# A two-layer encoder with a mixture of experts: block 0's rows picked by TensorE, a router with fewer operations, and the gated product in halves

## The chip, the cores and the metric

The kernel runs on one core of a Trainium2 chip. The metric is the device time of one execution in microseconds. The engines go by the names of the profile: PE is TensorE (PEld its weight loads), DVE is VectorE, ACT is ScalarE, POOL is GpSimd, SP is SyncE, which here only issues DMAs.

## The reference

Two layers. Each has a mixer (attention and a convolution in layer 0, differential attention in layer 1) and then a mixture of experts, around which the change is made. 512 tokens of 1024 numbers, 4 groups of 8 experts, top-1 group, then the top 2 experts in it, hidden width 512:

```python
def _hier_moe(h, w_group, b_group, w_expert, b_expert, w1, w3, w2):
    xt = h.reshape(N, D)                      # h = rmsnorm(x) * norm_ffn, N = 512, D = 1024
    pg = softmax(xt @ w_group + b_group)
    g_val, g_idx = top_k(pg, 1)
    el = (xt @ w_expert + b_expert).reshape(N, MOE_GROUPS, MOE_PER_GROUP)
    el_g = el[arange(N), g_idx]
    e_val, e_idx = top_k(softmax(el_g), 2)
    gate = g_val[:, None] * e_val / sum(e_val, axis=-1, keepdims=True)
    expert_id = g_idx[:, None] * MOE_PER_GROUP + e_idx
    ...                                       # tokens sorted by expert, in padded blocks
    def expert_block(args):
        xblk, e = args
        return (silu(xblk @ w1[e]) * (xblk @ w3[e])) @ w2[e]
    yb = lax.map(expert_block, (xb, blk_e)).reshape(P, D)
    y = zeros((N, D)).at[buf_tok].add(yb * buf_w[:, None], mode='drop')
    return y.reshape(B, S, D)                 # x = x + y
```

## The kernel before

The residual X lies in SBUF as four tiles of 128 tokens by 1024 numbers. Each engine's program is written out by hand, in order, with semaphores between them; `l` is the layer.

**Router** (TensorE L777, ScalarE L1104, VectorE L1416, GpSimd L1626). TensorE makes the logits of the 4 groups and 32 experts (L573) from transposed rows of X; VectorE scales them by each row's 1/rms (L1442), adds the biases (L1443), takes the best group and its two best experts, and makes one-hot rows OH and Mb. TensorE counts with them: each assignment's rank within its expert (L788), the tokens of each expert (L792), and from the number of 32-slot blocks of each expert the block at which it begins (L795). From rank and begin, VectorE makes two one-hot tables of the 1024 assignments: `slotsel` (which of 32 slots) and `blksel` (which block). Their product, weighted by the token number (`blkt`) or by the gate weight (`blkv`), is formed by TensorE in 64 small matmuls each (L800, L806) and gives for each block the 32 tokens, each four times over as quarter rows (idxI, tg column 0), and their gate weights (tg column 1). In the same time ScalarE (tiles 0 to 2) and GpSimd (tile 3, L1631) write X times 1/rms to HN, and ScalarE's queue stores HN to hn_dram (L1114). The end of these stores is s_hnst.

**Experts** (TensorE L809, ScalarE L1130, VectorE L1531). Tokens of one expert are in blocks of 32; there are 45 blocks in layer 0 and 50 in layer 1, and each expert has at least one. A block takes its rows from hn_dram by an indirect DMA that GpSimd issues (gather, L1640, into one of two buffers xg); blocks 0 to 3 are gathered before the loop. ScalarE copies them to xs (L1138, L1152), TensorE transposes xs (L815), VectorE multiplies by the norm's gain to xT (L1536). In a block, TensorE does in order: the product with w1 and w3 (L855, 64 matmuls in four column groups); the first two token sums of the block before (L824); the transpose of the next block's rows, first part (L815); the transposes of the gated product hh (L869); the next block's rows, second part; the product with w2 (L876, 32 matmuls); the other two token sums. Beside it ScalarE makes sgate (Silu, L1141), VectorE hh (L1550), ScalarE hT (L1143), yhi and xs, and VectorE adds the token sums to X, four adds of 128x512 after the first two sums and four after the other two (L1543).

**Weights.** SP issues w1, w3 and w2 of each expert, 2 MB each, into a ring of ten slots (L442). The first nine pieces are loaded while the mixer's end and the router run: one of them waits for s_hnst (L518), the tenth for the router's last table, s_gate (L525). Then `refill(e)` (L532) waits for w2 of expert e - 4 and w1, w3 of expert e - 3 to have been used by their last block before it issues the pieces of expert e:

```python
if e > 3:
    sp.wait_ge(s_g2[l], down)
    if e < NE - 1:
        load_piece(l, e, 0)
sp.wait_ge(s_g1[l], up)
```

All pieces go through one queue, in order.

## Time and profile before

| | us |
|---|---|
| median of 3 runs (1541.41 to 1545.32) | 1543.44 |
| the profiled execution | 1543.24 |
| its span, first to last instruction | 1541.4 |
| PE busy in it | 1310.4 (85%) |
| DVE busy | 904.5 (59%) |
| ACT busy | 543.1 (35%) |
| POOL busy | 403.1 (26%) |
| bytes moved by DMA | 455.65 MB, mean 296 GB/s |

A profile is one execution. Its first part gives the busy time of each engine; its second cuts the span into 40 equal slices (38.5 us each) and shows for each how busy an engine was, which clock TensorE was granted, and what the DMA engines moved. The chain of waits goes back from the last instruction to what released it, step by step. In rows of instructions in order of time, the two numbers are the start and the length in us; a bracket tells how long the engine stood idle before it and what released it. A row of SP that stands for several DMA issues begins with the first and ends with the last. Matmuls overlap, so a row of several gives the stretch from the first start to the last end.

### The profile page before, as it was taken

Reading aid. Unit: us, or ns where it says so; the run is one execution under the profiler, and the core shown is the slowest. Engines: PE = TensorE matmul, PEld = TensorE weight load, DVE = VectorE, ACT = ScalarE, POOL = GpSimd, SP = SyncE. Lnnn points to the kernel's source line nnn. Section 1 sums busy time; section 2 is a strip of 40 time slices with the busy share of each in tenths; the row PEclk is TensorE's granted clock in tenths of the full one; section 3 lists DMA queues with packets and bytes.
Section 4 is the critical chain, followed back from the end, with each engine's and each line's share of the span. In section 5 each row is a group of like instructions: output and inputs, shape, how many; then the busy total and the mean of one; then the engine's idle time right before and its main releaser. Section 6 shows DMA issues by size and latency. Waiting matters only on the chain.

```text
span 1541.4 us, 40500 instructions
## 1 busy us (share of the span) xinstructions
PE 1310.4 (85%) x16222; PEld 854.8 (55%) x16223; DVE 904.5 (59%) x1746; ACT 543.1 (35%) x1026; POOL 403.1 (26%) x552
## 2 busy tenths in 40 slices
PE   7998995977777879996999999959989799977673
PEld 5875684544444545553888545845555455544342
DVE  5475636655555557775433576365776577655445
ACT  4516743322222223333322587222333233322222
POOL 4022302322223233332000133013333233323222
PEclk9999997988899999997999999978999899998897
DMA  4313047999999999995332210878599999999994
GB/s 174 111 57 144 1 192 282 390 425 430 427 428 427 427 428 427 429 426 241 106 109 83 77 37 13 327 273 354 227 424 431 425 391 375 427 426 427 427 427 170
DMA packets 60464, 455.65 MB, mean 296 GB/s; under 512 B 6340, under 2 KB 7936, under 8 KB 27056
## 3 DMA queue, kind: packets, MB, share of 16 engines
q1 hardware_dynamic: 53712, 439.01, 69.3%
q0 software_dynamic: 4896, 8.41, 1.5%
q10 hardware_dynamic: 1728, 6.29, 1.0%
q8 instruction: 108, 1.77, 0.4%
q14 instruction: 20, 0.16, 0.0%
HBM read 452.34 MB, written 6.32 MB: 298 GB/s over the span
## 4 chain that ended last, share of the span: by engine, by line
PE 66%; DMA 21%; DVE 5%; issue 4%; ACT 3%; SPq 1%; POOL 0%; DVEq 0%; POOLq 0%; ACTq 0%
PE bank L403 19%; PE bank L855 19%; DMA wu<-in_w 15%; PE bank L876 8%; PE bank L824 6%; DMA wd<-in_w 4%; PE bank L718 2%; PE bank L730 2%; PE bank L629 2%; PE bank L869 1%; ACT hT L1143 1%; PE bank L815 1%; PE bank L760 1%; PE bank L573 1%; PE bank L683 1%
## 5 line engine op out<-in xcount | busy, mean ns | idle before, releaser
L855 PE MATMUL bank<-wu,xT 128*32 128x256 f32 x6080 | 393.0, 415 | 111.3 <-DMA wu<-in_w 74.1
L1543 DVE TENSOR_TENSOR X<-bank,X 128x512 f32<-128x512 f32 x776 | 480.5, 681 | 5.8 <-PE bank L824 2.8
L855 PEld LDWEIGHTS bank<-wu,xT 128*32 128x32 f32 x6080 | 207.0, 119 | 267.8 <-issue 164.5
L1660 POOL TENSOR_SCALAR Sm<-CT,tgc 128x512 fp32r<-128x512 f32 x96 | 151.0, 1573 | 566.1 <-PE bank L824 566.1
L876 PE MATMUL bank<-wd,hT 128*32 128x256 f32 x3040 | 185.7, 384 | 21.3 <-ACT hT L1143 18.6
L1550 DVE TENSOR_TENSOR hh<-bank,sgate 64x256 f32<-64x256 f32 x95 | 40.4, 426 | 220.8 <-ACT sgate L1141 220.8
L368 DVE TENSOR_TENSOR wlo<-raw,whi 128x512 fp32r<-128x512 f32 (+1 forms) x112 | 76.2, 692 | 131.4 <-ACT whi L360 131.3
L876 PEld LDWEIGHTS bank<-wd,hT 128*32 128x32 f32 x3040 | 107.3, 110 | 71.8 <-issue 35.0
L1148 ACT ACTIVATE yhi<-bank,tgc 128x256 fp32r<-128x256 f32 x95 | 45.0, 473 | 275.7 <-PE bank L824 275.7
L1141 ACT ACTIVATE sgate<-bank 64x256 f32<-64x256 f32 x95 | 35.8, 376 | 289.8 <-PE bank L855 289.8
L1647 POOL DMA_INDIRECT xg<-hn_dram,icol x102 | 112.1, 1099 | 77.8 <-POOL icol L1644 77.8
L824 PE MATMUL bank<-yhi,Sm 32*128 32x256 f32 x1552 | 123.1, 331 | 7.6 <-DMA xg<-hn_dram,icol 5.0
L824 PEld LDWEIGHTS bank<-yhi,Sm 32*128 32x128 f32 x1552 | 75.9, 185 | 87.1 <-DVE X L1543 66.5
L1141 ACT ACT_TABLE_LOAD x95 | 121.9, 1283 | 1.6
L360 ACT ACTIVATE whi<-raw 128x512 fp32r<-128x512 f32 (+1 forms) x112 | 67.8, 615 | 152.1 <-PE bank L403 142.6
L1557 DVE SCALAR_TENSOR_TENSOR ylo<-bank,tgc,yhi 128x256 fp32r<-128x256 f32 x95 | 46.0, 484 | 126.4 <-ACT yhi L1148 126.4
L824 PE MATMUL bank<-ylo,Sm 32*128 32x256 f32 x1552 | 102.8, 278 | 0.0
L403 PE MATMUL bank<-whi,hi 128*128 128x512 f32 x224 | 89.6, 400 | 1.4 <-DVE lo L1194 1.4
L403 PE MATMUL bank<-whi,lo 128*128 128x512 f32 x224 | 87.4, 390 | 0.0
L403 PE MATMUL bank<-wlo,hi 128*128 128x512 f32 x224 | 87.3, 390 | 0.0
L403 PE MATMUL bank<-hi,whi 128*128 128x512 f32 x208 | 81.1, 390 | 0.9 <-DVE lo L1194 0.9
L403 PE MATMUL bank<-hi,wlo 128*128 128x512 f32 x208 | 81.0, 389 | 0.0
(228 smaller groups left out, 1675.2 us busy)
## 6 DMA issues: line engine op xcount, KB each, us to landing
wu<-in_w SPq DMA_DIRECT2D x124, 2048.0 KB, 29.4
wd<-in_w SPq DMA_DIRECT2D x64, 2048.0 KB, 28.4
raw<-in_od_w_in SPq DMA_DIRECT2D x12, 1024.0 KB, 5.1
wu<-in_w SPq DMA_DIRECT2D x8, 1024.0 KB, 29.3
raw<-in_ev_w_in SPq DMA_DIRECT2D x6, 1024.0 KB, 5.1
raw<-in_ev_w_out SPq DMA_DIRECT2D x4, 1024.0 KB, 7.9
hn_dram<-HN ACTq DMA_DIRECT2D x8, 512.0 KB, 5.8
raw<-in_od_w_out SPq DMA_DIRECT2D x4, 1024.0 KB, 10.0
```

The costliest lines, as they stand in the source:

```text
L360: act.activation(chunked(whi[:, u % 4, 0:w], G, False), chunked(raw[:, c % 2, k % 4, 0:w], G, True), ACT.Copy).then_inc(s_uhi, 1)
L368: dve.tensor_tensor(chunked(wlo[:, u % 4, 0:w], G, False), chunked(raw[:, c % 2, k % 4, 0:w], G, True), chunked(whi[:, u % 4, 0:w].bitcast ...
L403: last = pe.matmul(b, lhsT, rhs, start=(k == 0 and n == 0), stop=(k == KD - 1 and n == 2))
L824: last = pe.matmul(B[bank + q][:, t % 2 * DQ:t % 2 * DQ + DQ], Sm[q * SLOT:q * SLOT + SLOT, t * P:t * P + P], part[q * SLOT:q * SLOT + SLO ...
L855: last = pe.matmul(B[1][q * SLOT:q * SLOT + SLOT, 0:HH], xT[:, k, :], WU[slot_of(e, q // 2)][:, k, q % 2 * HH:q % 2 * HH + HH], start=k == ...
L876: last = pe.matmul(B[3][q * SLOT:q * SLOT + SLOT, 0:DQ], hT[:, k, :], WD[slot_of(e, 2)][:, k, q * DQ:q * DQ + DQ], start=k == 0, stop=k == ...
L1141: act.activation(sgate[2 * SLOT:P, :], B[1][0:2 * SLOT, 0:HH], ACT.Silu).then_inc(s_sg[l], 1)
L1148: act.activation(yhi[:, :], B[3][:, 0:DQ], ACT.Copy, scale=tgc[:, 1:2]).then_inc(s_yev[l], 1)
L1543: dve.tensor_tensor(xq, B[bank + q][:, :].rearrange("p (t c) -> p t c", t=2), xq, ALU.add).then_inc(signal, 1)
L1557: dve.scalar_tensor_tensor(out=ylo[:, :], in0=B[3][:, 0:DQ], scalar=tgc[:, 1:2], in1=yhi[:, :].bitcast(F32), op0=ALU.mult, op1=ALU.subtrac ...
L1647: pool.indirect_dma_start(out=xg[:, odd, :], out_offset=None, in_=hn_dram[l].rearrange("t (q c) -> (t q) c", q=NQ), in_offset=bass.Indirec ...
L1660: pool.tensor_scalar(Sm[:, :], iotaT, tgc[:, 0:1], None, ALU.is_equal).then_inc(s_sel1[l], 1)
```

## The change

It does four things.

1. Block 0's rows are no longer gathered from hn_dram. VectorE makes `sel0`, a table of 512 tokens by 32 slots that holds a row's 1/rms where the token is in block 0; TensorE multiplies it with X itself, 16 matmuls of 128x256, into B[7], and ScalarE copies that to xs. X is read with a step of eight elements, the order in which HN was written. Gathers begin with block 1, which has its own column of the index table as offsets. TensorE transposes block 0's rows between the two table selections.
2. The router has fewer operations: group and expert logits lie 40 wide (4 empty groups at -3e38), so scaling and bias are one operation for each tile, read from PSUM; products and reductions over four tiles become one; the two experts are not sorted; block counts come from one accumulating operation; the block table comes straight from PSUM; the token and gate weights are put on slotsel (32 wide) instead of blksel (68 wide).
3. ScalarE writes all four tiles of normalised rows, tiles 0 and 1 to a new place (HNA), which do not wait for the logits; 1/rms itself is started after two of four transposed tiles. GpSimd writes none. ScalarE's two Exp move ahead of its wait for s_hnst.
4. In a block, sgate, hh, the transposes of hh, hT and the product with w2 are done in two halves with a semaphore each.

Besides, pairs of semaphores are merged, and three tables move to other places in SBUF. The parameter tile grows by 72 columns. The diff, cut to its core:

```diff
@@ TensorE, router
                 pe.wait_ge(s_nb, l + 1)
                 pe.matmul(B[4][:, 0:NE + 1], nbb[:, :], cbf[0:NE, 2, 0:NE + 1], start=True, stop=True).then_inc(s_cnt, 1)
 
-                pe.wait_ge(s_sel, l + 1)
+                pe.wait_ge(s_sel, 3 * l + 1)
+                for t in range(TT):
+                    row = X[:, t, :].rearrange("t (p k) -> t k p", k=KD)
+                    for q in range(NQ):
+                        last = pe.matmul(B[7][q * SLOT:q * SLOT + SLOT, 0:DQ].rearrange("s (a p) -> s a p", a=2), sel0[:, t, :], row[:, 2 * q:2 * q + 2, :],
+                                         start=t == 0, stop=t == TT - 1)
+                last.then_inc(s_idx, 1)
+
+                pe.wait_ge(s_sel, 3 * l + 2)
                 for j in range(8):
                     for q in range(NQ):
-                        last = pe.matmul(B[5][q * SLOT:q * SLOT + SLOT, 0:NBLK + 4], slotsel[:, j, :], blkt[:, j, :], start=j == 0, stop=j == 7)
+                        last = pe.matmul(B[5][q * SLOT:q * SLOT + SLOT, 0:NBLK + 4], slott[:, j, :], blksel[:, j, :], start=j == 0, stop=j == 7)
                 last.then_inc(s_idx, 1)
 
-                pe.wait_ge(s_vsel, l + 1)
+                pe.wait_ge(s_xcp[l], 3)
+                for a in range(2):
+                    last = pe.transpose(B[0][:, a * P:a * P + P], xs[:, a * P:a * P + P], ident)
+                last.then_inc(s_xtr[l], 1)
+
+                pe.wait_ge(s_sel, 3 * l + 3)
                 for j in range(8):
                     for q in range(NQ):
-                        last = pe.matmul(B[6][q * SLOT:q * SLOT + SLOT, 0:NBLK + 4], slotsel[:, j, :], blkv[:, j, :], start=j == 0, stop=j == 7)
-                last.then_inc(s_vidx, 1)
+                        last = pe.matmul(B[6][q * SLOT:q * SLOT + SLOT, 0:NBLK + 4], slotv[:, j, :], blksel[:, j, :], start=j == 0, stop=j == 7)
+                last.then_inc(s_idx, 1)
@@ TensorE, a block
                         token_sums(1)
-                        pe.wait_ge(s_xcp[l], b + 4)
-                        row_transposes((0,))
-                        pe.wait_ge(s_tabs, l + 1)
-                        pe.wait_ge(s_h[l], b + 1)
                         for a in range(2):
-                            last = pe.transpose(B[2][:, 2 * a * SLOT:2 * (a + 1) * SLOT], hh[:, a * P:a * P + P], ident[0:2 * SLOT, 0:2 * SLOT])
-                        last.then_inc(s_htr[l], 1)
-                        row_transposes((1,)).then_inc(s_xtr[l], 1)
+                            pe.wait_ge(*((s_tabs, l + 1), (s_ct, 16))[a])
+                            pe.wait_ge((s_h, s_h2)[a][l], b + 1)
+                            pe.transpose(hh_t[a], hh[:, a * P:a * P + P], ident[0:2 * SLOT, 0:2 * SLOT]
+                                         ).then_inc(s_htr[l], 1)
+                            if a == 0:
+                                pe.wait_ge(s_xcp[l], b + 4)
+                            last = row_transposes((a,))
+                        last.then_inc(s_xtr[l], 1)
                         wait_piece(2)
-                        pe.wait_ge(s_hT[l], b + 1)
-                        for k in range(FK):
-                            for q in range(NQ):
-                                last = pe.matmul(B[3][q * SLOT:q * SLOT + SLOT, 0:DQ], hT[:, k, :], WD[slot_of(e, 2)][:, k, q * DQ:q * DQ + DQ],
-                                                 start=k == 0, stop=k == FK - 1)
+                        for a in range(2):
+                            pe.wait_ge((s_hT, s_hT2)[a][l], b + 1)
+                            for c in range(2):
+                                k = 2 * c + a
+                                for q in range(NQ):
+                                    last = pe.matmul(B[3][q * SLOT:q * SLOT + SLOT, 0:DQ], hT[:, k, :], WD[slot_of(e, 2)][:, k, q * DQ:q * DQ + DQ],
+                                                     start=a == 0 and c == 0, stop=a == 1 and c == 1)
@@ ScalarE, router
-                for t in range(TT - 1):
-                    act.activation(HN[:, t, :].rearrange("q (k p) -> q k p", k=KD), X[:, t, :].rearrange("q (p k) -> q k p", k=KD),
+                act.wait_ge(s_rstd, l + 1)
+                for t in range(TT):
+                    if t == 2:
+                        act.wait_ge(s_lgps, l + 1)
+                    act.activation(norm_rows(t).rearrange("q (k p) -> q k p", k=KD), X[:, t, :].rearrange("q (p k) -> q k p", k=KD),
                                    ACT.Copy, scale=stats[:, 8 + t:9 + t]).then_inc(s_hn, 1)
                     if t >= 1:
                         store_rows(t - 1)
...
                 act.wait_ge(s_hnst, 16 * TT * (l + 1))
+                act.wait_ge(s_idx, 3 * l + 1)
+                act.activation(xs[:, :], B[7][:, 0:DQ], ACT.Copy).then_inc(s_xcp[l], 1)
                 act.activation(yhi[:, :], CT[:, 0:DQ], ACT.Copy, scale=0.0).then_inc(s_yev[l], 1)
@@ ScalarE, a block
-                    act.activation(sgate[2 * SLOT:P, :], B[1][0:2 * SLOT, 0:HH], ACT.Silu).then_inc(s_sg[l], 1)
-                    act.wait_ge(s_htr[l], b + 1)
-                    act.activation(hT[:, :, :].rearrange("p (c a) s -> p a c s", c=2), B[2][:, 0:FK * SLOT].rearrange("p (a c s) -> p a c s", a=2, c=2),
-                                   ACT.Copy).then_inc(s_hT[l], 1)
+                    for a in range(2):
+                        act.activation(sgate[2 * SLOT:P, a * P:a * P + P], B[1][0:2 * SLOT, 0:HH].rearrange("q (p a) -> q a p", a=2)[:, a, :], ACT.Silu
+                                       ).then_inc(s_sg[l], 1)
+                    for a in range(2):
+                        act.wait_ge(s_htr[l], 2 * b + a + 1)
+                        act.activation(hT[:, :, :].rearrange("p (c a) s -> p a c s", c=2)[:, a, :, :],
+                                       hh_t[a].rearrange("p (c s) -> p c s", c=2), ACT.Copy).then_inc((s_hT, s_hT2)[a][l], 1)
@@ VectorE, router
-                link(dve.tensor_tensor(lg[:, :, :], lgp, bcast(stats[:, 8:12], NG + NE), ALU.mult))
-                link(dve.tensor_tensor(lg[:, :, :], lg[:, :, :], br, ALU.add))
-                link(dve.tensor_copy(g8[:, :, 0:NG], lg[:, :, 0:NG]))
+                for t in range(TT):
+                    (link if t == TT - 1 else count)(dve.scalar_tensor_tensor(out=lg[:, t, :], in0=B[first + t][:, 0:NL], scalar=stats[:, 8 + t:9 + t],
+                                                                              in1=br, op0=ALU.mult, op1=ALU.add))
...
-                link(dve.tensor_copy(nbk[:, 0:1], B[3][0:NE, 0:1]))
-                link(dve.tensor_tensor(nbk[:, 1:1 + NTHR], nbk[:, 0:1].broadcast_to([NE, NTHR]), cst("thr")[0:NE, :], ALU.is_gt))
-                link(dve.tensor_reduce(nbk[:, NTHR + 1:NTHR + 2], nbk[:, 1:1 + NTHR], AX, ALU.add))
-                link(dve.tensor_scalar(nbk[:, NTHR + 2:NTHR + 3], nbk[:, NTHR + 1:NTHR + 2], 1.0, None, ALU.add))
+                link(dve.tensor_scalar(nbk[:, 1:1 + NTHR], cst("thr")[0:NE, :], B[3][0:NE, 0:1], 1.0, ALU.is_lt, ALU.add,
+                                       accum_out=nbk[:, NTHR + 2:NTHR + 3]))
...
+                count(dve.scalar_tensor_tensor(out=rk[:, 5, :].rearrange("p (t j) -> p t j", j=2), in0=rk[:, 3, :].rearrange("p (t j) -> p t j", j=2),
+                                               scalar=0.0, in1=bcast(stats[:, 8:12], 2), op0=ALU.is_equal, op1=ALU.mult))
...
+                link(dve.tensor_tensor(sel8[:, :, :, :].rearrange("p t j s -> p (t j) s"), slotsel[:, :, :], bcast(rk[:, 5, :], SLOT), ALU.mult))
+                dve.tensor_tensor(sel0[:, :, :], sel8[:, :, 0, :], sel8[:, :, 1, :], ALU.add).then_inc(s_sel, 1)
+                count(dve.tensor_tensor(slott[:, :, :], slotsel[:, :, :], bcast(cst("tokg"), SLOT), ALU.mult))
@@ VectorE, a block
-                    dve.wait_ge(s_sg[l], b + 1)
-                    dve.tensor_tensor(hh[:, :].rearrange("q (a p) -> q a p", a=2), B[1][2 * SLOT:P, 0:HH].rearrange("q (p a) -> q a p", a=2),
-                                      sgate[2 * SLOT:P, :].rearrange("q (p a) -> q a p", a=2), ALU.mult).then_inc(s_h[l], 1)
+                    for a in range(2):
+                        dve.wait_ge(s_sg[l], 2 * b + a + 1)
+                        dve.tensor_tensor(hh[:, a * P:a * P + P], B[1][2 * SLOT:P, 0:HH].rearrange("q (p a) -> q a p", a=2)[:, a, :],
+                                          sgate[2 * SLOT:P, a * P:a * P + P], ALU.mult).then_inc((s_h, s_h2)[a][l], 1)
                     dve.wait_ge(s_sum[l], b + 1)
                     add_sums(0, s_add[l])
@@ GpSimd
-                pool.wait_ge(s_lgps, l + 1)
-                pool.wait_ge(s_rstd, 2 * l + 1)
-                pool.tensor_scalar(HN[:, TT - 1, :].rearrange("q (k p) -> q k p", k=KD), X[:, TT - 1, :].rearrange("q (p k) -> q k p", k=KD),
-                                   stats[:, 8 + TT - 1:8 + TT], None, ALU.mult).then_inc(s_rstd, 1)
...
-                gather(0, 0)
-                gather(1, 1)
+                pool.wait_ge(s_xcp[l], 2)
+                rows_of(idxI[:, 1:2], 1)
                 pool.wait_ge(s_bktfin, 32)
                 pool.wait_ge(s_gate, 2 * l + 2)
```

## Rows read from the trace of the kernel before

**Rows 1.** The page's second part: what DMA moved in 40 slices.

```profile
GB/s 174 111 57 144 1 192 282 390 425 430 427 428 427 427 428 427 429 426 241 106 109 83 77 37 13 327 273 354 227 424 431 425 391 375 427 426 427 427 427 170
```

**Rows 2.** 10 us windows: PE, PEld, DVE, ACT, POOL busy, PEclk, DMA share, GB/s.

```profile
260.00:270.00 10.00, 4.74 (x130) 3.87 (x130) 4.35 (x21) 2.60 (x6) 4.12 (x5) 0.50 0.77 256
1100.00:1110.00 10.00, 9.40 (x157) 5.92 (x160) 8.10 (x15) 3.08 (x6) 3.01 (x4) 1.00 0.01 2
1270.00:1280.00 10.00, 9.69 (x176) 5.90 (x172) 6.82 (x14) 3.61 (x7) 3.69 (x5) 1.00 0.45 152
```

**Rows 3.** The chain of waits in order of time: start, length, what.

```profile
260.92 2.09 PE bank L800 x64
...
270.66 5.85 PE bank L855 x64
...
1044.75 6.21 PE bank L855 x64
...
1111.50 3.60 PE bank L855 x64
...
1154.58 5.35 PE bank L855 x64
...
1271.08 3.60 PE bank L855 x64
...
1481.52 33.20 DMA wd<-in_w
```

**Rows 4.** SP's DMA issues in order of time, both layers.

```profile
259.86 0.37 SPq L449 DMA_DIRECT2D wd<-in_w  x1
268.69 8.24 SPq L447 DMA_DIRECT2D wu<-in_w  x2
...
1070.80 44.68 SPq L447 DMA_DIRECT2D wu<-in_w  x2
...
1238.36 36.71 SPq L447 DMA_DIRECT2D wu<-in_w  x2
```

**Rows 5.** The router of layer 0 in order of time: start, length, engine, line.

```profile
246.04 3.84 POOL L1631 TENSOR_SCALAR HN<-X,stats 128x1024 f32<-128x1024 f32 x1 [1.00 <-PE bank L573]
246.32 1.98 DVE L1443 TENSOR_TENSOR lg<-lg,PR 128x144 f32<-128x144 f32 x1
...
250.77 0.55 DVE L1459 TENSOR_REDUCE elg<-elw 128x8 f32<-128x32 f32 x4
...
256.27 0.21 DVE L1487 CAST nbb<-nbk 32x128 bf16<-32x128 f32 x1
...
257.10 0.28 DVE L1493 TENSOR_TENSOR thrm<-rk,CT 128x120 f32<-128x120 f32 x1
...
258.19 0.42 DVE L1497 TENSOR_REDUCE rk<-pk 128x8 f32<-128x256 f32 x1
...
259.87 0.42 ACT L1123 ACTIVATE yhi<-CT 128x256 fp32r<-128x256 f32 x1 [7.65 <-DMA hn_dram<-HN]
...
260.14 0.72 DVE L1503 TENSOR_TENSOR blkt<-blksel,CT 128x544 f32<-128x544 f32 x1
```

**Rows 6.** One block of layer 0 in order of time.

```profile
608.54 0.38 ACT L1141 ACTIVATE sgate<-bank 64x256 f32<-64x256 f32 x1 [1.39 <-PE bank L855]
...
609.40 2.48 DVE L1543 TENSOR_TENSOR X<-bank,X 128x512 f32<-128x512 f32 x4
...
610.28 1.93 PE L876 MATMUL bank<-wd,hT 128*32 128x256 f32 x32 [0.20 <-ACT hT L1143]
...
612.84 3.66 PE L855 MATMUL bank<-wu,xT 128*32 128x256 f32 x64
```

**Rows 7.** ScalarE by line and form: count, busy us and mean ns, idle before.

```profile
L1141 ACT ACT_TABLE_LOAD x95 | 121.9, 1283 | 1.6
...
L919 ACT ACTIVATE HN<-X 128x1024 f32<-128x1024 f32 x12 | 12.6, 1051 | 17.1 <-DVE X L1543 13.2 <-DMA X<-in_x 3.7
L1116 ACT ACTIVATE HN<-X,stats 128x1024 f32<-128x1024 f32 x6 | 12.4, 2123 | 8.6 <-PE bank L573 8.6
```

200 lines of the change are left out of this document (93 added, 107 removed).

## The prediction

> **What bounds the kernel now.** I read the page's slices first: the row of GB/s stands at 425 to 430 from the ninth slice to the eighteenth and again late in the span, with a dip between [rows 1]. Those are the two expert phases, in which the weights of 32 experts stream through a ring of ten pieces. So I then asked, with windows, where the DMA engines pause inside these phases: a saved microsecond ends up in the span only if it shortens a pause. There are three places. In layer 0 the share is 0.77 while the router ends [rows 2]; after about 280 us it doesn't fall until the last piece. In layer 1 it is 0.01 in the window at 1100 and 0.45 in the one at 1270 [rows 2]. The queue's own rows say why [rows 4]: SP, which issues all pieces, stands still for most of 44.68 us from 1070.80 and of 36.71 us from 1238.36, until TensorE has done the last block of an expert with many blocks and frees a slot. The chain of waits, third, shows those stretches as blocks on TensorE back to back (nine starts from 1044.75 to 1111.50, eight intervals; fourteen from 1154.58 to 1271.08, thirteen intervals) and ends with a piece that waits 33.20 us in a full DMA queue [rows 3]. So three rates matter: the router, until the first block has left its slots; the block cycle in layer 1's two stretches of 8 and 13 intervals; and DMA elsewhere, which the change leaves alone. Last I read the router and one block in order of time [rows 5, 6].
>
> **Router up to the first selection.** Before, it runs from L1443 at 246.32 to the selection L800 at 260.92 [rows 3, 5]. Term by term:
> - L1443, 1.98 us for 144 columns, and the copy behind it go; four smaller operations replace the scaling ahead of them. A 128-column operation here takes 0.28 (L1493), so 40 columns pipelined cost a little over 0.1 each. Net -1.9.
> - four reductions of L1459 (0.55) and the four products ahead become one each of 128 columns at 0.28 [rows 5]: -0.5.
> - min, max and the second OH instruction go, and pk is one instead of two: -0.4. Three of the four steps that count blocks go, about 0.2 each by L1487: -0.6 (an accumulating form might give back 0.2).
> - thrm no longer waits for TensorE's round trip: L1487 to L1493 is 0.83 and becomes about 0.1 [rows 5]: -0.7.
> - blksel and blkt, 0.72 each by L1503, leave the path: -1.4. New on it are sel8 (256 columns, 0.46 from start to start by L1497), sel0 (0.3) and a small one: +0.85.
>
> Sum -4.65: the first selection starts at 256.3.
>
> Why L1443 costs 1.98 decides 1.7 of this. It starts 0.28 after GpSimd's 3.84 us scaling of HN [rows 5], which the change takes away. The Trainium skill ("SBUF — State Buffer", the section "SBUF: two separate sides") says that a VectorE operation with two SBUF inputs and a GpSimd operation that reads SBUF exclude each other; by that rule the 1.98 goes, and the trace agrees as far as it shows: L1443 reads lg and PR, both in SBUF, and its 1.98 lie inside the 3.84. If it were ScalarE's HN traffic instead, which stays, 1.7 of it would stay in each layer.
>
> **From the selection to the first block.** Before, L800 at 260.92 to L855 at 270.66 is 9.74 [rows 3]: selection, icol, gather, copy, transposes, loop entry. After, TensorE does in order: the row selection, 16 matmuls of 128x256; the index selection (2.0 by L800); two transposes (0.3); the gate selection (2.0); then the loop entry with its register reads, about 1.9 from the transposes to L855 now. The row selection isn't in the trace. From below it is a quarter of L855's 64 matmuls: 0.9 at full clock (3.60), 1.8 at half, which is the 0.50 that windows show here [rows 2, 3]. But it reads X with a step of eight elements, and ScalarE's HN pass with that step takes 2123 ns against 1051 for 1024 contiguous elements [rows 7], so from above twice 1.8, 3.6. I take 2.1, which is ScalarE's rate for four times 256 elements, as the matmul's own half-clock pace is nearly as slow. So 2.1 + 2.0 + 0.3 + 2.0 + 1.9 = 8.3, L855 starts at 264.6, and the start gains 6.1; bounds 4.4 (select 3.6 and a bit) to 6.5. Layer 1's router has the same rows, and I take 6.1 there too.
>
> A rule speaks against this step: the Trainium skill ("Advanced Engine Details and Errata", the section "SBUF Cachelines") has 16-byte lines, and a penalty where each access is to another line, as with a step of 32 bytes. ScalarE's ratio of two agrees; for TensorE no run here shows it yet. The page gives no price; by that ratio the selection is the 3.6 above, and each layer's start gains 1.5 less.
>
> What is moved with it: ScalarE now scales all four HN tiles (2.12 each), the first two without waiting for the logits, so its last store goes out some 0.8 earlier, and the stores' landing, now at 259.87 [rows 5], comes to about 259. ScalarE waits there and for the selection before it copies xs; behind that wait lie only the zeroing of yhi and ylo and block 1's copy. TensorE reaches the transposes at 260.4, so xs at 259.5 is in time, by about 1 us; without the earlier landing, by nothing. GpSimd loses a gather and an icol copy and issues block 1's gather about 3 us sooner, needed only in the middle of block 0. VectorE's wait for the indices has xT behind it; the indices are there 0.3 before the transposes end. SP gets s_gate about 5 us sooner than 268.69 [rows 4].
>
> **Clock in the first block.** It ran its 64 matmuls in 5.85 and 6.21 against 3.60 [rows 3], with the clock still at half. After, TensorE works almost without a break from 256.3 to 262.7 and rests 1.9 before L855, where before it was busy for 4.74 of the ten from 260 [rows 2]. I take it to be at full clock by then: another 2.2 and 2.6. If not, nothing.
>
> **Layer 0.** What counts is when DMA is busy without pause. From the issue at 259.86 to the third one from there (at the end of the 8.24 row, 276.5) 16.6 us pass [rows 4], in which two 2.1 MB pieces (4.9 each at 427 GB/s [rows 1]) and three gathers (0.3 each) move: 10.7. So 5.9 of pause can go, plus 0.8 for the earlier stores: 6.7 at most. The start plus clock offers 8.3, so **6.7**; with a cold clock 6.1. Faster blocks give nothing here.
>
> **Layer 1 and the halves.** The router gives 6.1 + 2.6 = 8.7. Then the cycle. In the row of a block, sgate starts at 608.54 (0.38), hh follows, VectorE adds 2.48 from 609.40, L876 starts at 610.28 and takes 1.9, the token sums 0.7, and the next L855 starts at 612.84 [rows 6]; a cycle is 8.02, the eight intervals less the first block's slow clock (66.75 - 2.6, over 8) [rows 3]. Halves let L876 start after the first hT half: sgate 0.28, hh 0.29, two transposes' worth, hT 0.22, some 0.4 earlier. But the sums then wait for VectorE's four adds, which end at 611.88; they start only when both hh halves are done, about as now. From there the sums need 0.65, so L855 starts at 612.53 where it did at 612.84. I take 0.3 a block; bounds 0 (added semaphores eat it) and 0.5 (L876's whole gain). 8 intervals give 2.4 before the first pause ends. After it the expert that starts at 1154.58 waits for a piece, so its shift is that of DMA, 11.1, and 13 more intervals give 3.9 until the second pause ends; that pause lasts about 5, so it can take it. Layer 1: 8.7 + 2.4 + 3.9 = **15.0**.
>
> The parameters grow by 72 columns (37 KB, at the first slice's 174 GB/s [rows 1]) ahead of the first weights: +0.2. The merged group-norm semaphores cost nothing, as nothing waits differently.
>
> **Sum.** 6.7 + 15.0 - 0.2 = 21.5. The profiled execution took 1543.24 (its span 1541.4, and 1.84 around it), the median is 1543.44: 1543.24 - 21.5 = 1521.7, say 1522. With the clock cold 1525.
>
> **Rivals.**
> - *Halves give nothing.* The adds speak for it: they bind 0.25 after L876 would end. Then 6.3 is missing: 1528. 0.17.
> - *The row selection pays for its step and L1443's time stays.* ScalarE's ratio speaks for the first, GpSimd's overlapping row against the second. 1.5 + 1.7 less at each start; layer 0 then gives 5.1, layer 1 11.8: 1526. If the step cost fourfold (7.2), layer 0 gives 3 and layer 1 10: 1530. 0.10 for both.
> - *The change doesn't do what it says:* block 0 still waits for the HN stores. At 259.87 it costs nothing; if they landed 3 later, the start gives 3.1 and layer 1 12, layer 0 2.9: 1528. 0.06.
> - *Slower: the second Silu of a block loads its table again.* A load takes 1283 ns and there are 95, one for each block [rows 7]. On the way from sgate to the adds it would lengthen a cycle by 1.0: 21 intervals turn +6.3 into -21, while layer 0's blocks stay under DMA's pace: 1543 - 6.7 - 8.7 + 21 = 1549. It decides from 0.73 a block on (15.4 over 21). Against it: the Copies between two Silu now bring no further load. 0.03.
>
> **Numbers.** 0.64 for the forecast, whose own range, from cold clock and 0.2 a block to 0.45 a block, is 1518 to 1527. The range 1517 to 1530 leaves out the slow table, a fourfold step and half of what is worse in halves. About 0.3% (4.6 us) is what a measurement of this kernel can tell from no change. Slower 0.03 is the table; same 0.04 is what I give, out of the second and third rival, to both at once and worse than priced; faster 0.93 is the rest.
>
> **What would show it.** L1443's successors under 0.6 in all; the row selection's 16 matmuls near 2; L855 first at 264 to 265 less whatever came before, with 3.6 or 5.9 beside it; DMA share near 1 through 260 to 280; block starts 7.7 apart in layer 1; the pause at 1100 ending 11 sooner against its layer's start, the one at 1270 some 15. A block cycle of 8.0 or more, or a selection over 4, would make the forecast wrong.

## The result and the profile after

The changed kernel takes 1529.99 us (median of four executions, 1526.84 to 1531.20) against 1543.83 (median of four). The ratio is 0.9913, with a 95% interval of 0.9900 to 0.9926 (the two medians alone give 0.9910). That is 13.8 us less, where 21.5 were forecast, and 1529.99 lies at the upper edge of the range of 1517 to 1530. The profiled execution took 1531.20, its span 1529.4.

The page of the kernel after, its second part, the same slices as [rows 1]:

```profile
PEclk9999998998899999997999999989999899999896
DMA  4313047999999999995332210879599989999993
GB/s 176 111 57 145 1 193 294 427 428 427 428 428 428 426 429 427 428 426 229 107 110 84 78 37 13 330 275 412 209 427 428 428 363 417 428 426 429 429 425 147
```

The eighth slice, where layer 0's blocks begin, moves 427 GB/s where it moved 390: this is the pause that the router makes. The dips in layer 1 (412, 209, 363) are still there.

To compare two traces one needs a common event. I take VectorE's first operation on the logits of a layer. In the kernel before it is this row in each layer, and in the kernel after the next two (start, length, line, operation):

```profile
245.98 0.31 DVE L1442 TENSOR_TENSOR lg<-bank,stats 128x144 f32<-128x144 f32 x1 [2.03 <-PE bank L573]
...
1020.29 0.31 DVE L1442 TENSOR_TENSOR lg<-bank,stats 128x144 f32<-128x144 f32 x1 [2.03 <-PE bank L573]
```

```profile
245.33 0.76 DVE L1465 SCALAR_TENSOR_TENSOR lg<-bank,stats,PR 128x40 f32<-128x40 f32 x4 [2.23 <-PE bank L578]
...
1013.53 0.76 DVE L1465 SCALAR_TENSOR_TENSOR lg<-bank,stats,PR 128x40 f32<-128x40 f32 x4 [2.23 <-PE bank L578]
```

From one to the other, layer 0 with layer 1's attention takes 774.31 before and 768.20 after: 6.1 gained, 6.7 forecast. From the second to the end of the span it is 521.1 before and 515.9 after: 5.2 gained, **15.0 forecast**. So layer 1 is what has to be explained. The 0.65 by which the first row itself is earlier can't be put down to the change: in the profiles below, whose kernels are alike up to there, this row stands anywhere from 244.65 to 246.40. The three parts make 12.0 us, the difference of the two spans; the medians differ by more, as the profiled execution is the longest of its four.

The following table is worked out from block starts (L855 before, L873 after), all in us after layer 1's logits row. The last two columns are the experiment in which one copy is moved (below).

```
                                before   after   gain  forecast   copy moved  gain
first block                      24.46   18.64    5.8     6.1       18.52      5.9
second block                     35.05   30.09    5.0     8.7       27.03      8.0
ninth block (end of 8 intervals) 91.15   85.71    5.4    11.1       82.59      8.6
end of the 13 intervals         250.73  243.65    7.1    15.0      240.07     10.7
last w2 product starts          494.47  487.76    6.7              484.17     10.3
end of the span                 521.1   515.9     5.2    15.0      512.3       8.8
```

Three losses can be read in the column after: 3.7 up to the second block (0.3 of it at the first), then too little in the intervals (some 4 in all), and 1.5 at the very end.

The first loss, in order of time, kernel after, layer 0 (start, length, engine, line; in brackets how long the engine stood idle and for whom):

```profile
255.89 3.90 PE L806 MATMUL bank<-X,sel 128*32 128x256 f32 x32 [2.93 <-DVE sel L1515]
...
259.58 1.16 PE L813 MATMUL bank<-blksel,slott 128*32 128x68 f32 x64
...
261.04 1.15 PE L824 MATMUL bank<-blksel,slotv 128*32 128x68 f32 x64
262.61 5.53 SPq L452 DMA_DIRECT2D wu<-in_w  x2
...
264.09 3.66 PE L873 MATMUL bank<-wu,xT 128*32 128x256 f32 x64 [1.90 <-issue]
...
269.07 0.42 ACT L1158 ACTIVATE xs<-xg 128x256 f32<-128x256 f32 x1 [8.16 <-DMA xg<-hn_dram,idxI]
269.50 1.28 ACT L1162 ACT_TABLE_LOAD   x1
...
270.79 0.43 ACT L1162 ACTIVATE sgate<-bank 64x128 f32<-64x128 f32 x2
...
271.54 0.24 PE L885 MATMUL bank<-CT,hh 64*128 64x64 f32 x1 [3.11 <-DVE hh L1558]
...
272.43 3.45 PE L897 MATMUL bank<-wd,hT 128*32 128x256 f32 x32
```

Block 0 is there early and at full clock, as forecast: 264.09, and 3.66 where it took 5.85 [rows 3]. Its product ends at 267.7. But L1162, its Silu, stands in ScalarE's queue behind L1158, the copy of block 1's rows, and L1158 waits for block 1's gather. Behind the copy, and so on the way to the Silu, stands a load of ScalarE's table of functions as well (ACT_TABLE_LOAD, 1.28), which in later blocks lies beside their product. So the Silu begins at 270.79, TensorE rests for 3.11, and its w2 product then runs partly at the half clock again (3.45, where a block in full swing has 1.93). In layer 1 the rest is 2.36 and the product 2.78:

```profile
1036.38 0.42 ACT L1158 ACTIVATE xs<-xg 128x256 f32<-128x256 f32 x1 [7.28 <-DMA xg<-hn_dram,idxI]
1036.82 1.28 ACT L1162 ACT_TABLE_LOAD   x1
1038.11 0.43 ACT L1162 ACTIVATE sgate<-bank 64x128 f32<-64x128 f32 x2
```

The gather's rows in the chain of waits:

```profile
261.99 7.06 DMA xg<-hn_dram,idxI
...
1030.11 6.25 DMA xg<-hn_dram,idxI
```

The second loss, a block in full swing, kernel after (compare [rows 6]):

```profile
280.67 0.29 PE L842 MATMUL bank<-ylo,Sm 32*128 32x256 f32 x4
...
281.07 0.24 PE L885 MATMUL bank<-CT,hh 64*128 64x64 f32 x1
281.16 2.48 DVE L1546 TENSOR_TENSOR X<-bank,X 128x512 f32<-128x512 f32 x4
...
281.25 0.33 PE L833 MATMUL bank<-CT,xs 128*128 128x128 f32 x1
...
281.50 0.27 PE L885 MATMUL bank<-CT,hh 64*128 64x64 f32 x1
...
281.71 0.33 PE L833 MATMUL bank<-CT,xs 128*128 128x128 f32 x1
...
281.96 1.93 PE L897 MATMUL bank<-wd,hT 128*32 128x256 f32 x32
...
283.83 0.19 PEld L842 LDWEIGHTS bank<-yhi,Sm 32*128 32x128 f32 x4 [0.41 <-DVE X L1546]
```

TensorE no longer waits for hT, but between 280.67 and 281.96 it does four transposes one behind the other, 0.18 to 0.25 each. The w2 product starts 5.36 after its block's start (276.60), 5.47 before, and the starts of 1217.64 and 1257.18, five intervals apart, give a cycle of 7.91 against 8.02: 0.11, not 0.30. VectorE's adds, which I had watched, end at 283.64, a quarter of a microsecond ahead of the w2 product, and the token sums' first weights follow at 283.83.

### The profile page after: what moved, and what is told of

The parts are those of the page before. It is cut to its first block, busy times and chain, and to the rows that moved or that the text cites. A ratio compares the mean times of both kernels' runs of the same rounds, so it can differ in the third digit from the quotient of the medians.

```text
span 1529.4 us, 41346 instructions
## 1 busy us (share of the span) xinstructions
PE 1320.4 (86%) x16286; PEld 843.5 (55%) x16287; DVE 903.9 (59%) x1805; ACT 569.3 (37%) x1218; POOL 392.7 (26%) x548
## 4 chain that ended last, share of the span: by engine, by line
PE 67%; DMA 22%; DVE 4%; issue 4%; ACT 2%; SPq 1%; POOL 0%; DVEq 0%; POOLq 0%; ACTq 0%
PE bank L408 19%; PE bank L873 18%; DMA wu<-in_w 16%; PE bank L897 8%; PE bank L842 5%; DMA wd<-in_w 4%; PE bank L833 2%; PE bank L885 2%; PE bank L723 2%; PE bank L735 2%; PE bank L634 2%; PE bank L765 1%; PE bank L578 1%; DMA xg<-hn_dram,idxI 1%; DVE X L1546 1%
## 5 line engine op out<-in xcount | busy, mean ns | idle before, releaser
L873 PE MATMUL bank<-wu,xT 128*32 128x256 f32 x6080 | 386.4, 411 | 119.8 <-DMA wu<-in_w 83.4
L873 PEld LDWEIGHTS bank<-wu,xT 128*32 128x32 f32 x6080 | 205.1, 118 | 271.4 <-issue 164.8
L1558 DVE TENSOR_TENSOR hh<-bank,sgate 64x128 f32<-64x128 f32 x190 | 47.5, 289 | 217.6 <-ACT sgate L1162 217.6
L1162 ACT ACTIVATE sgate<-bank 64x128 f32<-64x128 f32 x190 | 41.0, 263 | 286.0 <-PE bank L873 286.0
L1649 POOL DMA_INDIRECT xg<-hn_dram,icol x98 | 108.6, 1108 | 74.7 <-POOL icol L1657 74.7
L897 PEld LDWEIGHTS bank<-wd,hT 128*32 128x32 f32 x3040 | 90.5, 111 | 64.8 <-issue 2.9
```

Source lines behind the costliest of these rows:

```text
L873: last = pe.matmul(B[1][q * SLOT:q * SLOT + SLOT, 0:HH], xT[:, k, :], WU[slot_of(e, q // 2)][:, k, q % 2 * HH:q % 2 * HH + HH], start=k == ...
L897: last = pe.matmul(B[3][q * SLOT:q * SLOT + SLOT, 0:DQ], hT[:, k, :], WD[slot_of(e, 2)][:, k, q * DQ:q * DQ + DQ], start=a == 0 and c == 0 ...
L1162: act.activation(sgate[2 * SLOT:P, a * P:a * P + P], B[1][0:2 * SLOT, 0:HH].rearrange("q (p a) -> q a p", a=2)[:, a, :], ACT.Silu).then_in ...
L1558: dve.tensor_tensor(hh[:, a * P:a * P + P], B[1][2 * SLOT:P, 0:HH].rearrange("q (p a) -> q a p", a=2)[:, a, :], sgate[2 * SLOT:P, a * P:a ...
L1649: pool.indirect_dma_start(out=xg[:, odd, :], out_offset=None, in_=hn_dram[l].rearrange("t (q c) -> (t q) c", q=NQ), in_offset=bass.Indirec ...
```

## The experiments

All times but one (which says so) are medians of four to six executions beside the kernel before on the same chip; the ratio to it has an interval of 0.0013 to 0.0021 to each side.

**Block 1's copy behind block 0's Silu** (run three times, on three chips).

```diff
@@ ScalarE, experts
-                act.wait_ge(s_xg[1][l], 16)
-                act.wait_ge(s_xtr[l], 1)
-                act.activation(xs[:, :], xg[:, 1, :], ACT.Copy).then_inc(s_xcp[l], 1)
-                with act.Fori(0, tot) as b:
+                one(0)      # sgate, then the three lines above, then hT, yhi and the copy for block 2
+                with act.Fori(1, tot) as b:
+                    one(b)
```

> Change against the kernel after: on ScalarE, block 1's copy of xs and its wait for block 1's gather move from ahead of block 0's Silu to behind it (block 0's pass is written out ahead of the loop). Theory 1, the copy blocks block 0: in the kernel after, block 0's product was done at 267.7 but its Silu began only at 270.79, behind the copy that waited for the gather's landing at 269.05. Then the Silu begins near 267.8 in layer 0, TensorE waits only for the copy (about 269.5) at the row transposes, the w2 product begins about 270.5 instead of 272.43, and layer 1's second block starts 2 us sooner (3 if the clock stays up); layer 0's gain is swallowed by DMA. Time: 2 to 3.5 us under the kernel after, ratio to the kernel before 0.989 to 0.990. Rival, block 0 waits for the gather in any case, since TensorE's row transposes of block 1 need the same copy: no change, ratio 0.9913.

Measured: 1525.12, ratio 0.9886. Its rows in layer 0:

```profile
263.71 3.66 PE L873 MATMUL bank<-wu,xT 128*32 128x256 f32 x64 [1.89 <-issue]
...
267.43 0.43 ACT L1160 ACTIVATE sgate<-bank 64x128 f32<-64x128 f32 x2 [5.90 <-PE bank L873]
...
268.84 0.42 ACT L1165 ACTIVATE xs<-xg 128x256 f32<-128x256 f32 x1 [0.98 <-DMA xg<-hn_dram,idxI]
...
270.03 1.93 PE L897 MATMUL bank<-wd,hT 128*32 128x256 f32 x32
```

The Silu no longer waits, the product with w2 starts at 270.03 and runs at full clock. In layer 1 the second block starts 7.95 after the first, which is a whole cycle and no wait (11.45 in the kernel after). In layer 0 TensorE still waits 0.89 for the copy, at the row transpose. To see that the difference to the kernel after is no matter of the chip, both ran side by side:

> The kernel after, unchanged, to stand on one chip beside the two that follow: 1530 by the runs so far, ratio 0.9913.

> The kernel with block 1's copy behind block 0's Silu, again, beside the kernel after: 4 to 5 us less than it if the first comparison holds; if that was chance between two chips, the same as it.

1530.02 (0.9929) and 1527.40 (0.9905); the shortest execution of the first (1529.83) is longer than the longest of the second (1528.19). By ratio the copy is worth 0.0024 and 0.0027, 3.7 to 4.2 us; by the medians side by side 2.6. The table above has this second run's rows: second block 3.1 sooner than in the kernel after. (The third run, below, has 0.9901; from layer 1's logits to the end the first and third take 511.9 and 512.9.) So theory 1 holds: of the 7.7 us that are missing, this one queue order is 2.6 to 4.2.

With the first pass written out, ScalarE's table loads fell from 95 to 2 as well. In the cycle that has no part: the loads lay beside the product of their block, and the cycle is 7.92 with 2 loads and 7.91 with 95. In block 0 it has one. Layer 1's Silu starts 3.72 after its block with the copy moved and 5.94 in the kernel after; of these 2.22, 0.5 is the wait for the gather, 0.42 the copy and 1.28 the load behind it (in layer 0 1.26, 0.43 and 1.28). The load stood there because of the queue's order, but no run moves the copy and keeps the load in the loop, so how much of the gain would be left with it isn't shown.

**The gather, with the next weight piece held back.**

```diff
@@ SP
                 sp.wait_ge(s_gate, 2 * l + 2)
+                sp.wait_ge(s_xg[1][l], 16)
                 load_piece(l, 3, 0)
```

> The kernel after, with SP holding the first weight piece behind the router until block 1's gather has landed. Theory 1, the gather took 7.06 and 6.25 us (3.2 in the kernel before) because it shares the DMA engines with this piece: it lands in 3.2 to 4.5, block 0's Silu no longer waits for the copy, layer 1's second block starts 2 to 3 us sooner; in layer 0 the DMA engines rest for up to 2 us in return. Time 1527 to 1530, ratio 0.9895 to 0.9913. Rival, the gather is slow for another reason (the piece issued just before it, or its own list of rows): it stays at 6 to 7 us, and the held piece costs its delay in layer 0, 1530 to 1534, ratio 0.9913 to 0.994.

Measured: 1530.68, ratio 0.9921. The gather lands in 6.08 and 4.51 instead of 7.06 and 6.25:

```profile
261.68 6.08 DMA xg<-hn_dram,idxI
...
1033.01 4.51 DMA xg<-hn_dram,idxI
```

So part of its time was this piece, and other profiles bear it out: in all others with the row selection, where the piece isn't held, layer 0's gather takes 6.86 to 9.21, and layer 1's 5.75 to 7.63 where it goes out 3.6 to 4.5 behind the piece before it, as here (4.4). What is left goes with that earlier piece: here the gathers land 0.3 and 0.9 behind it (in layer 0 it was issued at 258.66, 2.1 MB, and landed at 267.45), and in the two profiles where layer 1's gather goes out 4.8 and 5.2 behind it, it takes 4.55 and 3.90 with nothing held. No run holds the earlier piece. Nothing is gained, and the two layers answer differently: from logits to logits, layer 0 takes 771.4 instead of 768.2 (3.2 worse), and layer 1's rest 512.5 instead of 515.9 (3.4 better). Layer 0's loss stands in the windows (DMA share and GB/s are the last two columns; this kernel, then the kernel after):

```profile
266.00:268.00 2.00, 2.00 (x44) 1.17 (x36) 0.00 (x0) 0.21 (x1) 0.62 (x1) 1.00 0.27 82
```

```profile
266.00:268.00 2.00, 2.00 (x43) 1.13 (x36) 0.00 (x0) 0.00 (x0) 0.93 (x1) 1.00 0.96 410
```

This is the clearest sign that layer 0 is paced by DMA and layer 1's start is not.

**Block 0 gathered again**, with the shorter router and the halves kept.

```diff
@@ GpSimd
-                pool.wait_ge(s_xcp[l], 2)
-                rows_of(idxI[:, 1:2], 1)
+                gather(0, 0)
+                gather(1, 1)
@@ ScalarE, router
-                act.wait_ge(s_idx, 3 * l + 1)
-                act.activation(xs[:, :], B[7][:, 0:DQ], ACT.Copy).then_inc(s_xcp[l], 1)
...
```

> The kernel after without the row selection: block 0's rows are gathered again, with the shorter router and the halves kept. Theory 1, what the selection gives the start (about 1.5 us and the higher clock in block 0) was taken back by block 0's wait for block 1's copy: block 0 starts near 265.6 with 5.3 to 5.9 for its product, but block 1 starts 10.5 us behind it instead of 12.5 and 11.45, so that layer 1's second block comes within 1 us of the kernel after's: 1529.5 to 1531, ratio 0.991 to 0.992. Rival, the selection's start gain reaches the end: 4 us more than the kernel after, 1534, ratio 0.9938.

Measured: 1535.60, ratio 0.9964, so the rival is right and more. The shorter router and the halves together are worth 0.0036, or 5.6 us; the row selection gives the rest, 5.6 us by the medians of this kernel and the kernel after, 5.4 and 7.9 by the ratios of the latter's two runs. My theory 1 fell, and the rows (of the longest of its executions, 1541.43, so only the order counts) show why:

```profile
257.83 0.37 SPq L454 DMA_DIRECT2D wd<-in_w  x1
...
259.09 1.27 POOL L1634 DMA_INDIRECT xg<-hn_dram,icol  x1 [0.87 <-POOL icol L1642]
...
265.55 0.42 ACT L1150 ACTIVATE xs<-xg 128x256 f32<-128x256 f32 x1 [6.99 <-DMA xg<-hn_dram,icol]
...
267.39 6.75 SPq L452 DMA_DIRECT2D wu<-in_w  x2
268.40 5.33 PE L865 MATMUL bank<-wu,xT 128*32 128x256 f32 x64 [1.69 <-issue]
```

After its logits the first gather goes out 4.15 us sooner than in the kernel before (14.42 against 18.57), yet lands only 0.9 sooner: it now goes out 1.3 behind a weight piece instead of 4.7. Block 0 is late and at half clock, and SP's next piece, which waits for the gate table and so for block 0's rows, leaves as late as before. So what the selection removes is the wait for the gather behind the weights, in which most of a shorter router is lost: block 0 starts 0.95 sooner after its logits than in the kernel before.

**What the row selection costs.**

```diff
@@ TensorE, router
-                    row = X[:, t, :].rearrange("t (p k) -> t k p", k=KD)
+                    row = X[:, t, :].rearrange("t (k p) -> t k p", k=KD)
```

> The kernel after, with the row selection reading 256 contiguous columns of X for each of its 16 matmuls instead of every eighth; this leaves out the permutation of the columns, so the first block of each layer computes with other numbers, and layer 1's routing may differ. Read only for the selection itself. In the kernel after its sets of four matmuls stand 0.46 us apart, eight times (3.7 us), and the clock rises behind it. Theory 1, the step of eight costs TensorE twice the time: the selection takes about 1.8 and the first block starts 1.5 to 1.9 us sooner. Rival, the matmuls of four-byte numbers take 0.46 at this clock whatever the step: 3.7 us again, and my 2.1 was wrong for another reason.

One execution, read for its rows:

```profile
255.65 3.64 PE L806 MATMUL bank<-X,sel 128*32 128x256 f32 x32 [2.93 <-DVE sel L1515]
259.06 1.60 PE L813 MATMUL bank<-blksel,slott 128*32 128x68 f32 x64
```

From its start to L813's it takes 3.41 with contiguous columns, 3.69 with the step of eight, both at a granted clock of 0.50. The rival holds. TensorE pays 8% for the step, not the double of ScalarE's [rows 7].

**TensorE's order in a block**: the first row transpose again ahead of those of hh, alone and together with the moved copy.

```diff
@@ TensorE, expert
+                        pe.wait_ge(s_xcp[l], b + 4)
+                        row_transposes((0,))
                         for a in range(2):
...
-                            if a == 0:
-                                pe.wait_ge(s_xcp[l], b + 4)
-                            last = row_transposes((a,))
-                        last.then_inc(s_xtr[l], 1)
+                        row_transposes((1,)).then_inc(s_xtr[l], 1)
```

> Change against the kernel after: on TensorE, the first transpose of the next block's rows stands ahead of both transposes of hh again, where the kernel before had it; the product stays in halves. Theory 1, TensorE's own work bounds the cycle and the change had moved one transpose out of its wait onto the path: the cycle goes from 7.91 to about 7.70 and, over 21 intervals of layer 1, 4.4 us go: ratio 0.988 to 0.989. Rival, the cycle hangs on VectorE's four adds, which end at 283.64 while the sums that need them start at 283.83: cycle 7.85 to 7.91, ratio 0.9905 to 0.9913.

> Both edits together: block 1's copy behind block 0's Silu, and the row transpose ahead of those of hh. If both theories hold, their gains add, as they lie in different stretches of layer 1 (the first block, and 21 block intervals): 6.4 to 8 us under the kernel after, 1522 to 1524, ratio 0.986 to 0.987. If only the copy mattered 1527 to 1528, only the order 1525 to 1526, neither 1530.

Measured: 1528.86 (0.9910) alone, 1525.98 (0.9887) together, neither apart from the same kernel without this edit. The cycle falls to 7.83 and 7.82.

The run alone also shows when the copy's place costs little. Its executions lie apart, 1525.24 and 1525.52 against 1528.86 to 1531.35, and the profiled one is the shortest. There the copy still stands ahead of the Silu, but layer 1's gather lands soon,

```profile
1028.45 4.55 DMA xg<-hn_dram,idxI
```

and the second block starts 8.38 after the first, where the kernel after has 11.45. So the order costs what the gather is late, and that differs from one profile to the next. A block of the run alone:

```profile
1243.54 3.66 PE L873 MATMUL bank<-wu,xT 128*32 128x256 f32 x64
...
1247.80 0.33 PE L833 MATMUL bank<-CT,xs 128*128 128x128 f32 x1
1248.06 0.39 PE L887 MATMUL bank<-CT,hh 64*128 64x64 f32 x2
...
1248.74 1.93 PE L896 MATMUL bank<-wd,hT 128*32 128x256 f32 x32
...
1251.37 0.42 PE L873 MATMUL bank<-wu,xT 128*32 128x256 f32 x4
```

The w2 product starts 5.20 after the block, 0.16 sooner, but the next block 2.63 after it instead of 2.54. The expected 4.4 us were wrong: 0.08 a block, and of these 1.7 us the medians show nothing. Is it VectorE's adds that take back the rest?

```diff
@@ VectorE, experts
-                    dve.wait_ge(s_yev[l], b + 2)
-                    dve.scalar_tensor_tensor(out=ylo[:, :], ...
                     dve.wait_ge(s_sumd[l], b + 1)
                     add_sums(1, s_add[l])
+                    dve.wait_ge(s_yev[l], b + 2)
+                    dve.scalar_tensor_tensor(out=ylo[:, :], ...
```

> On top of both edits (copy behind the Silu, row transpose first): VectorE does the adds of the second half of the token sums ahead of ylo instead of behind it. In the run with both edits the cycle is 7.82. Theory 1, VectorE's chain (yhi, ylo, adds of 2.48) binds the first token sums and TensorE's order alone could not gain more: the cycle falls to 7.70 or less, 2.5 us over 21 intervals, but the pauses behind the two stretches grow, and the first block after each then runs at the lower clock again, so that 1 to 2 us come out: ratio 0.9875 to 0.988. Rival, TensorE's own 7.8 of work is the floor: 7.80 to 7.82 and the ratio of the run with both edits, 0.9887.

Measured: 1525.23, 0.9892, cycle 7.83. The second half's adds now end 1.1 ahead of the token sums that need them (1249.14 and 1250.26 in one block) and nothing moves. No matmul row of TensorE in that block has idle time ahead of it. So the rival holds: its own work fills the 7.83, and the 7.7 that I had forecast were out of reach without taking work from TensorE. Whether VectorE would then have let it go faster isn't shown, as its other four adds end just as the other token sums begin:

```profile
1251.22 2.49 DVE L1554 TENSOR_TENSOR X<-bank,X 128x512 f32<-128x512 f32 x4
...
1253.73 0.21 PEld L842 LDWEIGHTS bank<-yhi,Sm 32*128 32x128 f32 x4 [0.41 <-DVE X L1554]
```

**The halves undone**, in the kernel after and with the copy moved: `sgate`, `hh`, the transposes and `hT` in one piece, as in the kernel before (here TensorE's part).

```diff
@@ TensorE, expert
-                        for a in range(2):
...
-                            pe.wait_ge((s_h, s_h2)[a][l], b + 1)
...
+                        pe.wait_ge(s_h[l], b + 1)
+                        for a in range(2):
+                            last = pe.transpose(B[2][:, 2 * a * SLOT:2 * (a + 1) * SLOT], hh[:, a * P:a * P + P], ident[0:2 * SLOT, 0:2 * SLOT])
+                        last.then_inc(s_htr[l], 1)
```

> The kernel after with the gated product, its transposes and hT in one piece again, in the order of the kernel before; the selected first block and the shorter router stay. Theory 1, the halves are worth the 0.11 a block by which the cycle fell (8.02 to 7.91): cycle 8.02, 2.3 us more than the kernel after over 21 intervals, ratio 0.9928. Rival, the halves are worth the forecast 0.30 and something else that the change brought took the rest: cycle 8.2, 6.3 us more, ratio 0.9954. If the halves are worth nothing and the cycle fell for another reason: 7.91 and 0.9913.

> Block 1's copy behind block 0's Silu, and the gated product, its transposes and hT in one piece again. Theory 1, the halves are worth 0.11 a block and nothing else hangs on them: the cycle is 8.02, and 21 intervals give 2.3 us more than the kernel with the copy moved alone, less what shorter pauses and a warmer first block behind them save: 0.5 to 2.3 more. Rival, the forecast 0.30 a block was there and covered by the wait for the copy: 5 to 6 more.

Measured: 1531.57 (0.9931; cycle 8.01) and 1527.52 (0.9906; cycle 8.02) beside 1527.40 for the same with halves. The 0.11 a block are there, and theory 1 holds for the cycle. At the end they count for 0.1 to 2.8 us. In the second pair the halves are 3.6 ahead after the 13 intervals (240.07 against 243.73 after the logits), 3.0 when the last piece lands (484.17 against 487.18), and 1.4 at the end of the span. What is lost between the last two is TensorE's clock. The last w2 product takes 1.93 or 1.94 in all three profiles without halves (the kernel before among them), and 3.1 to 3.6 in ten of the eleven with halves and without filler. The engine stands idle longer ahead of that last piece: 1.2 to 2.2 with halves, 0.27 and 0.38 in the two without (the kernel before has 1.34).

**TensorE kept busy ahead of the last piece**: idle matmuls in the last expert's block, on top of the moved copy. Ten, then two.

```diff
@@ TensorE, expert
+                        if final:
+                            for _ in range(10):
+                                pe.matmul(B[3][:, 0:256], ident, CT[:, 0:256], start=True, stop=True)
                         wait_piece(2)
```

> The kernel with block 1's copy behind block 0's Silu, and in the last expert's blocks ten matmuls of 128x256 whose result nobody reads, between the row transpose and the wait for the last weight piece (about 1.15 us of work). In that kernel's profile TensorE waits 1.19 us for this piece, and the w2 product behind it takes 3.61 at a granted clock of 0.59; in the kernel without halves it waits 0.38 and the product takes 1.93. Theory 1, the idle before the piece costs the clock and gives back what the halves had gained: the product takes 1.93 again, the end comes 1.7 us sooner, ratio near 0.989 against 0.990 for the kernel with the copy moved. Rival, the clock falls for what lies further back (1.30 of wait inside the product before): the product still takes 3.5, nothing changes or 0.1 is lost.

Measured: 1530.94 (0.9925). The product takes 1.93, but the ten matmuls take 4.48, not 1.15, so that it starts some 3.0 later and 1.3 is lost: I had sized them by matmuls that run on 32 columns of TensorE, four side by side. One on all 128 columns takes 0.45. The rest of the 3 to 4 us lies in layer 0 of this profile, which takes 770.67 from logits to logits; block 0's product took 5.35 there, at a granted clock of 0.68.

> As the kernel with ten filler matmuls before the last piece, but with two. By the run before, one such matmul takes 0.45 here, so two take 0.9 and end before the piece lands (the wait is 1.19). Theory 1, the idle just before the piece costs the clock: the last product takes 1.93, and the end comes 1.7 us sooner than in the kernel with the copy moved, ratio 0.989. Rival, two are too few, or the earlier wait of 1.30 has decided already: the product takes 3.5 and nothing changes.

> The kernel with block 1's copy behind block 0's Silu, beside the one with two filler matmuls: 1525 to 1527.5 by the two comparisons so far, ratio 0.9886 to 0.9905; its last product at 3.5 to 3.6.

1525.18 (0.9884) with two, 1527.33 (0.9901) without, side by side. The last rows and the window over them, without and then with (in a window, the third value from the end is the granted clock):

```profile
1496.44 3.50 PE L897 MATMUL bank<-wd,hT 128*32 128x256 f32 x32 [1.36 <-DMA wd<-in_w]
```

```profile
1496.00:1500.00 4.00, 3.56 (x36) 1.52 (x40) 1.02 (x3) 0.00 (x0) 0.00 (x0) 0.57 0.02 4
```

```profile
1497.50 1.03 PE L893 MATMUL bank<-CT 128*128 128x256 f32 x4
...
1498.85 1.93 PE L900 MATMUL bank<-wd,hT 128*32 128x256 f32 x32 [0.32 <-DMA wd<-in_w]
```

```profile
1498.00:1502.00 4.00, 3.13 (x51) 1.60 (x49) 1.60 (x4) 0.45 (x1) 0.33 (x1) 1.00 0.08 15
```

The granted clock over the product is 0.57 (nearly all at 1.2 of the two levels) without and 1.00 (2.4) with. The row is 1.6 shorter. The medians differ by 2.1, but the intervals of the two ratios overlap (0.9862 to 0.9905 and 0.9881 to 0.9921), and the moved copy's first run had 0.9886 without fillers: the times alone don't show the gain. That the idle time decides alone isn't shown: the kernel after, in its second profile, waited 1.19 there and kept the clock (1.93), as the kernel before did after 1.34:

```profile
1501.55 1.93 PE L897 MATMUL bank<-wd,hT 128*32 128x256 f32 x32 [1.19 <-DMA wd<-in_w]
```

This last kernel, 1525.2, is the fastest of the study, with the moved copy's first run (1525.1) and the one with VectorE's adds ahead (1525.2); the three can't be told apart.

## Why the prediction was wrong, step by step

- **Router up to the selection: right in sum.** The selection starts at 255.89, or 256.5 without the 0.65 by which all of it was earlier; forecast 256.3. L1443's 1.98 became 0.76 for scaling and bias together, where I had asked for less than 0.6. Why it had taken 1.98 stays open: the change took away GpSimd's operation and the second input in SBUF at once, and made four operations of 40 columns out of one of 144. The Trainium skill ("SBUF — State Buffer", section "SBUF: two separate sides") has it that a VectorE operation with two inputs in SBUF and a GpSimd operation that reads SBUF exclude each other. The trace agrees only in part: L1443 was slow there, but its row (246.32 to 248.30) ends 1.58 before GpSimd's, inside which it lies, so that by these rows it was not shut out.
- **The row selection: its size wrong, its bounds too.** 3.7 us against 2.1. I took L855's "x64" [rows 3] for its matmuls and counted the selection's 16 as a quarter; but the code has 8 times 4 there, and the profile shows two rows for each matmul of four-byte numbers (the selection's 16 are x32). So 16 are half of L855: 1.8 at full clock and 3.6 at half, without any penalty for the step. The bounds of 0.9 and 1.8 had the same error, and so have the counts of the description above: L855 is 32 matmuls, L876 16, L800 and L806 32 each. The rule on 16-byte lines in the Trainium skill ("Advanced Engine Details and Errata", section "SBUF Cachelines") gave the same 3.6 for another reason; a penalty is there, but the contiguous run shows it to be 0.28 of 3.69. It cost nothing in the end, and that is luck: the clock rises behind the selection, and the next two table selections take 1.16 and 1.15, where I had 2.0 each.
- **Block 0's start and clock: right.** 5.9 and 5.8 gained after the logits' rows, forecast 6.1, by the two errors that cancel; 3.66 for the product in both layers. The clock was a choice and not worked out, and it doesn't always hold: of the fourteen profiles with the selection, one has layer 0's product at 5.35 (the ten fillers).
- **"Behind that wait lie only the zeroing of yhi and ylo and block 1's copy", and "needed only in the middle of block 0": the step that failed.** I listed the copy but not what stands behind it in ScalarE's queue, block 0's own table load and Silu. And I gave the gather no time at its new place. In the kernel before it took 3.2 us (out at 264.55, copied from 267.74) with the last weight piece 4.7 ahead and no other until it had landed; I had moved a weight piece 5 us ahead ("SP gets s_gate about 5 us sooner") and not asked whom it would meet. 2.6 to 4.2 us by the moved copy; with it layer 1's second block is 8.0 sooner, forecast 8.7.
- **HN stores land 0.8 earlier: wrong.** Their last issue ends at 251.66 instead of 253.29, 1.0 sooner even without the 0.65, but SP's row that they release stands at 259.19, the 0.65 and nothing more. The DMA engines are full until shortly before: a share of 1.07, 0.97 and 0.95 in the windows from 244 to 256, and 0.43 and 0.03 in the two of 2 us behind. From 248 to 256 the stores' own queue moves 1.73 MB and the weights' 1.13 MB. So I take the end of the stores to be set by the bytes that are to be moved and not by the last issue; no run tests that. Layer 0's 6.7 had counted on this 0.8; from logits to logits it gained 6.1, and 5.9 to 7.8 in the three profiles with the copy moved.
- **Halves: the mechanism right, the term mis-sized.** 0.11 a block instead of 0.30, 4 us over 21 intervals. I looked for the bound in VectorE's adds; it is first of all TensorE itself, whose transposes had been in the wait that the halves took away.
- **Not in the sum at all:** the clock at the last product, 1.6. Why it falls in ten of eleven profiles stays open in part, as said above.

In layer 1 these make up the difference. Of the 9.8 that are missing (15.0 against 5.2), 3.6 are the copy (8.8 gained with it moved), 4.0 the halves and 1.6 the last product; 0.6 is left, within what two profiles of one kernel differ (515.9 and 513.9 for the kernel after, the second with the clock up at the end).

Of the rivals, the fourfold step (1530) came nearest in time, by chance: the selection took 3.69 and not 7.2. Of "halves give nothing" (1528) two thirds are there, as the halves gave 0.11 of 0.30. The second table load of a block did not come: 95 before and after. Of the two signs that were to make the forecast wrong, a cycle of 8.0 and a selection over 4, neither came (7.91 and 3.69); the signs that failed are the cycle of 7.7 and the pauses, which ended 5.4 and 7.1 sooner where 11 and 15 were asked.

## What to carry to other kernels

Where a change lets a block start sooner by another way, read every queue behind the wait that stays: what the early block needs next may stand behind an instruction that waits for the late one. Price a DMA by the traffic at its new time, not its old one. And before a wait is to be shortened, add up the engine's own work in the cycle: if it would fill what is to be left, as here the 7.8, the forecast can't come without taking work away.

## What the runs showed of the hardware

- A matmul with four-byte numbers has two rows in the profile. 32 of 128x256 on 32 columns, four side by side, took 3.66 at full clock, 0.46 for each four; one on 128 columns took 0.45, so four narrow ones cost what one wide one does.
- A step of 32 bytes cost TensorE 8% (3.69 against 3.41, both at a granted clock of 0.50). ScalarE's pass with that step took double the time of one without (2123 against 1051 ns), but the two do different operations.
- A gather that took 3.2 us with the last weight piece issued 4.7 ahead and none behind took 5.75 to 9.21 between two weight pieces, the earlier 2.4 to 4.5 ahead, and leaving 4.15 us sooner brought 0.9.
- The clock can fall at a short rest where nobody looks: behind a rest of 1.36 the last product took 3.50 at a granted clock of 0.57, and with 1.03 of idle matmuls in the rest 1.93 at 1.00. It need not fall: two other profiles kept it after rests of 1.19 and 1.34.
- A table load on ScalarE took 1.28 and was free where it lay beside TensorE's product; behind a copy that waited it came on top of the wait.
